# First norm of an encoder kernel: shift and scale through column-tiled TensorE, sums of squares from the feature copy of x

## The chip, the cores and the metric

The kernel runs on one core of a Trainium2 chip. The metric is the device time of one execution in microseconds (us): the median of three runs is 1181.94 us (1181.81 to 1183.28). Engines are written as in the profile: PE is TensorE (PEld its weight loads), DVE is VectorE, ACT is ScalarE, POOL is GpSimd, SP is SyncE, which issues the DMAs.

## The reference, cut to what matters

Two sequences of 256 tokens (one prompt, one sample) of width 1024 go through two encoder layers. Each layer begins with a norm whose shift and scale come from a conditioning vector `c`, one per sequence:

```python
c_act = jax.nn.silu(c)
mod = c_act @ w_ada[l] + b_ada[l]                  # 1024 -> 6 * 1024
shift_a, scale_a, gate_a, shift_f, scale_f, gate_f = split(mod)
h = rms_norm(x, g_attn) * (1.0 + scale_a) + shift_a
proj = h @ w_in                                    # 1024 -> 1184
...
```

All is fp32. Products of activations and weights are made in three passes: every operand is split into a high part that the fast fp32r product takes exactly and a low rest, and hi·hi, hi·lo and lo·hi are added up.

## The kernel before, in words

`x` lies in SBUF by features: eight tiles (`KD`) of 128 features by 512 tokens. The input projection of a layer is made in three column chunks (`CHUNKS`); the first, 512 columns of queries, takes for each feature tile k and each of four token tiles t one `product` of three matmuls (L687, L688, L693) into PSUM bank t. Weights come as slots of 128x1024 floats in a ring of four: SP loads one (`load_slot`, L524), ACT makes the high part (`split_hi`, L1243), POOL the low part (`lo_slot`, L600), PE waits for both (`slot`, L680).

In layer 0 the first chunk is special, since h is made while it runs. For each feature tile k DVE makes `xn` = x · scale · 1/rms (L1750, two sequences), ACT adds the shift and rounds to `h_hi` (L1300), DVE makes the rest `h_lo` (L1759), and PE then runs the twelve matmuls of tile k. What this needs is made just before and between:

- **The scale** by DVE: `scale_sum` (L1716) multiplies a tile of `w_ada`, transposed by the host so that output features lie on the partitions, by the silu of c spread over all partitions (`c_all`), and sums along the row; two passes per tile, one per sequence; `scale_end` (L1724) adds the bias and multiplies by the gain. Three tiles are done ahead, five inside the loop over k.
- **The shift** by PE: `shift_tile` (L813) loads eight 128x128 pieces of `w_ada` as weights and streams the two columns of `cact` through each, eight fp32 matmuls that appear as 16 rows; ACT adds the bias (`take_shift`, L1281). Tile k + 2 follows the products of tile k.
- **1/rms** from a second copy of x by tokens (`x_tok`, four loads L534): ACT squares and sums each row (`square_rows`), one square root, DVE inverts it (`root_inverse`), and PE spreads the inverse over all partitions (`norm_roots`, L703).
- `keep_warm` and `keep_warm_by_columns` are products of ones whose results nobody reads.

Order is fixed by hand: each engine runs its program in order, and waits on semaphores. SP issues the loads in the written order: ada and shift tiles, token rows, slots and x tiles alternate (L536 to L573). The ring of `ada_raw` has four places and `load_ada` waits for the reader of four tiles ago. In the attention of layer 0, PE already makes two of the modulation vectors in another way, `stream_products` and `stream_select` (L1045 to L1069): four column groups of 32 columns of the array, each with a piece of c as weights (`c_pad`), let 256 columns of `w_ada` stream; a second product with `sel` adds the four groups up.

Of the kernel before, what the change touches and what calls it, by code (L numbers as in the profile page):

```python
# [252 lines left out]
def encoder_kernel(nc, x_t, x_rows, c_t, c_rows, w_slots, shift_slots, ada_slots, params, g_qk, g_fin, tables, q_table, ident_d, y_t):  # L253
    ctx = ExitStack()
    with ctx:
# [53 lines left out]
        scale1 = put("scale1", [P, KD])  # L309
# [24 lines left out]
        shift0 = put("shift0", [P, KD, SLOT], at=at_act)  # L334
# [4 lines left out]
        x_tok = put("x_tok", [P, TT, D_MODEL], at=at_proj)  # L339
# [6 lines left out]
        sel = scale1[:, 0:NSEQ]  # L346
# [43 lines left out]
        shift0_landed = [sem(f"shift0_landed{k}") for k in range(KD)]  # L390
        shift_full = sem("shift_full")
        shift_done = sem("shift_done")
# [3 lines left out]
        rows_landed = [sem(f"rows_landed{t}") for t in range(TT)]  # L396
# [112 lines left out]
        def _(sp):  # L509
            def load_ada(n_vec, kt):  # L510
# [3 lines left out]
                if K_PE <= before < K_PE + N_PE:  # L514
                    sp.wait_ge(ada_streamed, before - K_PE + 1)
                else:
                    sp.wait_ge(ada_used, ADA_RING + before + 1 - (N_PE if before >= K_PE else 0))
# [9 lines left out]
            def load_shift(k):  # L527
                sp.dma_start(shift0[:, k, :], shift_slots[k]).then_inc(shift0_landed[k], 16)
# [4 lines left out]
            def load_rows(t):  # L533
                sp.dma_start(x_tok[:, t, :], x_rows[:, t, :]).then_inc(rows_landed[t], 16)  # L534

# [3 lines left out]
            load_ada(0, 0)  # L539
            sp.dma_start(par[:, 0, 0:PC_FIRST], params[:, 0, 0:PC_FIRST]).then_inc(par_first_landed, 16)  # L540
            load_shift(0)
            load_ada(0, 1)
            load_rows(0)
            load_slot(0)
            load_rows(1)
            load_ada(0, 2)
            load_rows(2)
            load_rows(3)
            load_shift(1)
            load_x(0)  # L550
            load_ada(0, 3)
            load_shift(2)
            load_slot(1)
            load_x(1)
            load_ada(0, 4)
            load_shift(3)
            load_slot(2)
            load_ada(0, 5)
            load_shift(4)
            load_x(2)  # L560
            load_ada(0, 6)
            load_shift(5)
            load_slot(3)
            load_ada(0, 7)
            load_shift(6)
# [3 lines left out]
            load_x(3)  # L569
            load_shift(7)  # L570
# [17 lines left out]
        def _(pool):  # L588
# [5 lines left out]
            pool.wait_ge(c_ready, 1)  # L594
# [79 lines left out]
        def _(pe):  # L674
# [138 lines left out]
            def shift_tile(j):  # L813

                pe.wait_ge(shift0_landed[j], 16)
                if j >= 2:
                    pe.wait_ge(shift_done, j - 1)
# [1248 lines left out]
def _pack(inp):  # L2066
# [16 lines left out]
    for n in STREAMED:  # L2083
        ada[n] = by_rows[ORDER[n]]
# [67 lines left out]
```

## Time and profile before

| what | us |
|---|---|
| median of three runs | 1181.94 (1181.81 to 1183.28) |
| the profiled execution | 1182.05 |
| its span in the trace | 1180.1 |
| PE busy | 1147.2 (97%) |
| DVE busy | 747.7 (63%) |
| POOL busy | 580.4 (49%) |
| ACT busy | 507.9 (43%) |

The span runs from the first to the last instruction of the trace; 1.95 us of the execution lie around it. A share of busy time is a mean over stages. Matmuls are pipelined, so their busy times overlap a little: the distance from one start to the next is what a matmul costs in a row of them. A matmul of plain fp32 appears as two rows.

### The profile page before, as it was taken

To read this page: it belongs to the slowest core of one execution; us is meant where nothing else is said; L and a number is where in the kernel's file an instruction comes from. 1 tells how busy PE (TensorE), PEld (TensorE's weight loads), DVE (VectorE), ACT (ScalarE), POOL (GpSimd) and SP (SyncE) were. 2 spreads that over 40 slices of the span, in tenths; PEclk is the share of its full clock that TensorE was granted. 3 is DMA by queue.
4 is the path that set the end of the run, shared out by engine and by line. 5 is a ranking of instruction groups with operands and counts; after the bars stand their busy time and mean duration, and the time that the engine had idled before them with its cause. 6 is when DMAs were issued, how large, how long until landed. Compare 5 with 4: busy or idle time off the path is not lost.

```text
span 1180.1 us, 18741 instructions
## 1 busy us (share of the span) xinstructions
PE 1147.2 (97%) x6264; PEld 955.4 (81%) x6264; DVE 747.7 (63%) x1466; ACT 507.9 (43%) x922; POOL 580.4 (49%) x783
## 2 busy tenths in 40 slices
PE   9999999999999999998999999999999999999996
PEld 6897677898888887787898966799888888888886
DVE  5888666767767777688666687746774133312445
ACT  5345764354422344133444567535443134423442
POOL 2482342645555355536766324244555445454462
PEclk9999999999999999998999999999999999999998
DMA  9843620424455444554433221022433222332222
GB/s 347 322 159 122 220 73 19 161 72 161 160 174 201 165 143 173 196 179 160 149 119 108 72 72 37 19 72 82 145 131 108 96 85 95 99 107 89 89 89 72
DMA packets 44123, 151.68 MB, mean 129 GB/s; under 512 B 5138, under 2 KB 7954, under 8 KB 44052
## 3 DMA queue, kind: packets, MB, share of 16 engines
q1 hardware_dynamic: 44052, 150.77, 36.8%
q8 instruction: 40, 0.66, 0.2%
q14 instruction: 31, 0.25, 0.1%
HBM read 148.65 MB, written 2.10 MB: 128 GB/s over the span
## 4 chain that ended last, share of the span: by engine, by line
PE 35%; issue 31%; POOL 21%; POOLq 11%; DVE 1%; DVEq 0%; ACT 0%; ACTq 0%
POOL w_lo L600 21%; PE ps L687 11%; PE ps L688 11%; PE ps L693 11%; POOLq L602 7%; POOLq L660 2%; POOLq L658 1%; PE ps L819 1%; PE ps L808 1%; PE ps L788 0%; DVE ada_prod L1716 0%; PE ps L796 0%; DVE x L1655 0%; POOLq L613 0%; DVE h_lo L1759 0%
## 5 line engine op out<-in xcount | busy, mean ns | idle before, releaser
L600 POOL TENSOR_TENSOR w_lo<-w_raw,w_hi 128x256 fp32r<-128x256 f32 x712 | 540.4, 789 | 478.0 <-ACT w_hi L1243 445.6
L687 PE MATMUL ps<-h_hi,w_hi 128*128 128x512 f32 (+1 forms) x864 | 318.0, 368 | 5.7 <-POOLq L603 5.6
L688 PE MATMUL ps<-h_lo,w_hi 128*128 128x512 f32 (+1 forms) x864 | 317.1, 367 | 0.0
L693 PE MATMUL ps<-h_hi,w_lo 128*128 128x512 f32 (+1 forms) x864 | 316.7, 367 | 0.0
L1243 ACT CAST w_hi<-w_raw 128x1024 fp32r<-128x1024 f32 x178 | 183.4, 1048 | 197.4 <-PE ps L687 196.8
L2006 DVE SCALAR_TENSOR_TENSOR u_sb<-ps,par,u_sb 128x510 f32<-128x510 f32 x176 | 131.8, 749 | 110.5 <-ACT u_sb L1448 96.5
L687 PEld LDWEIGHTS ps<-h_hi,w_hi 128*128 128x128 f32 x864 | 163.8, 190 | 33.2 <-POOLq L603 6.8
L693 PEld LDWEIGHTS ps<-h_hi,w_lo 128*128 128x128 f32 x864 | 163.9, 190 | 26.7
L688 PEld LDWEIGHTS ps<-h_lo,w_hi 128*128 128x128 f32 x864 | 163.9, 190 | 26.0
L687 PE MATMUL ps<-a_hi,w_hi 128*128 128x512 f32 (+1 forms) x400 | 147.0, 367 | 4.1 <-DVEq L1703 4.1
L693 PE MATMUL ps<-a_hi,w_lo 128*128 128x512 f32 (+1 forms) x400 | 146.2, 365 | 0.0
L688 PE MATMUL ps<-a_lo,w_hi 128*128 128x512 f32 (+1 forms) x400 | 146.1, 365 | 0.0
L1538 DVE SCALAR_TENSOR_TENSOR ada_prod<-ada_raw,ps 128x512 f32<-128x512 f32 x192 | 124.2, 684 | 7.8 <-issue 0.9
L1448 ACT ACTIVATE u_sb<-ps,par 128x512 f32<-128x512 f32 x88 | 66.9, 773 | 92.9 <-PE ps L693 92.9
L1701 DVE SCALAR_TENSOR_TENSOR x<-ps,mod,x 128x256 f32<-128x256 f32 x96 | 42.1, 480 | 101.9 <-PE ps L693 100.7
L687 PEld LDWEIGHTS ps<-a_hi,w_hi 128*128 128x128 f32 x400 | 75.9, 190 | 18.6 <-issue 6.5
L1452 ACT ACTIVATE sil<-u_sb 128x512 f32<-128x512 f32 x44 | 27.8, 632 | 135.3 <-DVEq L2011 135.3
L693 PEld LDWEIGHTS ps<-a_hi,w_lo 128*128 128x128 f32 x400 | 75.8, 190 | 12.1
L688 PEld LDWEIGHTS ps<-a_lo,w_hi 128*128 128x128 f32 x400 | 75.8, 189 | 11.8
L687 PE MATMUL ps<-w_hi,h_hi 128*128 128x512 f32 (+2 forms) x192 | 67.1, 350 | 1.1 <-DVE h_lo L1759 0.9
L693 PE MATMUL ps<-w_hi,h_lo 128*128 128x512 f32 (+2 forms) x192 | 66.2, 345 | 0.0
L688 PE MATMUL ps<-w_lo,h_hi 128*128 128x512 f32 (+2 forms) x192 | 66.0, 344 | 0.0
(181 smaller groups left out, 1496.1 us busy)
## 6 DMA issues: line engine op xcount, KB each, us to landing
w_raw<-w_slots SPq DMA_DIRECT2D x178, 512.0 KB, 3.5
ada_raw<-ada_slots SPq DMA_DIRECT2D x88, 512.0 KB, 4.0
shift<-shift_slots SPq DMA_DIRECT2D x8, 512.0 KB, 12.8
x_tok<-x_rows SPq DMA_DIRECT2D x4, 512.0 KB, 9.9
x<-x_t SPq DMA_DIRECT2D x4, 512.0 KB, 13.8
y_t<-x SPq DMA_DIRECT2D x3, 512.0 KB, 2.9
y_t<-x SPq DMA_DIRECT2D x1, 256.0 KB, 2.9
y_t<-x SPq DMA_DIRECT2D x2, 128.0 KB, 2.7
```

Of the source, the lines that this page charges most:

```text
L600: nc.gpsimd.tensor_tensor(w_lo[:, j, c], w_raw[:, j, c], w_hi[:, j, c].bitcast(F32), ALU.subtract)
L602: nc.gpsimd.drain()
L660: nc.gpsimd.drain()
L687: hh = mm(out, stat[0], mov[0], start=first, stop=False)
L688: hl = mm(out, stat[0], mov[1], start=False, stop=False)
L693: return mm(out, stat[1], mov[0], start=False, stop=last)
L1243: nc.scalar.copy(w_hi[:, j, :], w_raw[:, j, :]).then_inc(hi_done, 1)
L1448: A(u_sb[:, e, half, :], ps[:, bank(key), :], ACT.Identity, bias=par[:, L, bass.ds(ft + PC_CB, 1)], scale=par[:, L, bass.ds(ft + (PC_CW + ...
L1452: A(sil[:, e, :], u_sb[:, e, 1, :], ACT.Silu).then_inc(sil_ready, 1)
L1538: V.scalar_tensor_tensor(out=ada_prod[:, 512 * s:512 * s + 512], in0=ada_raw[:, q % 4, 512 * t:512 * t + 512], scalar=1.0, in1=ps[:, 6 + s ...
L1701: V.scalar_tensor_tensor(out=xs, in0=ps[:, bank(key), c], scalar=gate, in1=xs, op0=ALU.mult, op1=ALU.add)
L2006: V.scalar_tensor_tensor(out=u3[:, :, dst:dst + SEQ - 1], in0=p3[:, :, src:src + SEQ - 1], scalar=par[:, L, bass.ds(at + (PC_CW + tap * 2 ...
```

## The change

Both vectors of the first norm go through PE in the column-tiled way. A tile j now needs two loads (`first_raw` and `ada_raw`), holding the first and the second half of the input features, each with 256 columns: 128 of the shift and 128 of the scale. `columns(j)` runs eight products in four column groups, ACT copies the 256 columns to SBUF (`take_columns`), `column_sums(j)` adds the four groups with two products, and ACT makes scale and shift of the tile (`take_vectors`). DVE's `scale_sum` and `scale_end` are gone. The squares are taken by ACT from the feature copy (`square_x`), DVE adds the eight tiles, PE sums over partitions by a product with ones, and ACT makes 1/rms as exp(-0.5 ln). The copy by tokens and its four loads (2 MB) are gone. Copies of c go to DVE. The products of ones that followed the first shift tile are gone.

```diff
 # SP
+            def load_first(j):
+                sp.dma_start(first_raw[:, j, :], first_slots[j]).then_inc(first_landed[j], 16)
+                load_ada(0, j)
...
             sp.dma_start(ident[:], ident_d).then_inc(ident_landed, 16)
             sp.dma_start(par[:, 0, 0:PC_FIRST], params[:, 0, 0:PC_FIRST]).then_inc(par_first_landed, 16)
+            load_x(0)
             load_slot(0)
+            for q in range(1, KD // 2):
+                load_x(q)
+            load_first(0)
+            load_first(1)
             load_slot(1)
+            load_first(2)
+            load_first(3)
             load_slot(2)
...
 # PE
             pe.wait_ge(const_ready, 1)
-            keep_warm(8, 5)
+            keep_warm(6, 5)
...
+            def columns(j):
+                b = 4 + j % 2
+                pe.wait_ge(first_landed[j], 16)
+                pe.wait_ge(ada_landed[j % 4], 16 * (j // 4 + 1))
+                if j >= 2:
+                    pe.wait_ge(vector_done, j - 1)
+                for r in range(2):
+                    raw = first_raw[:, j, :] if r == 0 else ada_raw[:, j % 4, :]
+                    for g in range(4):
+                        last = mm(ps[32 * g:32 * g + 32, b, 0:2 * P], c_pad[:, 4 * r + g, :], raw[:, g * 2 * P:(g + 1) * 2 * P],
+                                  start=r == 0, stop=r == 1)
+                last.then_inc(columns_full, 1)
+
+            def column_sums(j):
+                b = 4 + j % 2
+                pe.wait_ge(columns_taken, j + 1)
+                for f in range(2):
+                    at = 2 * P + f * NSEQ
+                    last = mm(ps[:, b, at:at + NSEQ], part_sb(j)[:, f * P:f * P + P], sel, start=True, stop=True)
+                last.then_inc(vector_full, 1)
+
+            pe.wait_ge(c_padded, 1)
+            columns(0)
+            pe.wait_ge(sq0_summed, 1)
+            for s in range(NSEQ):
+                mm(ps[:, 6 + s, 0:SEQ], ones[:], sq0[:, 0, s * SEQ:(s + 1) * SEQ], start=True, stop=True).then_inc(sums0_full, 1)
+            column_sums(0)
+            columns(1)
+            pe.wait_ge(c_rows_ready, NSEQ)
...
                         for t in range(TT):
+                            if t == 2:
+                                if k == 0:
+                                    column_sums(1)
+                                if k + 2 < KD:
+                                    columns(k + 2)
...
                         if k + 2 < KD:
-                            shift_tile(k + 2)
+                            column_sums(k + 2)
 # ACT
+            square_x(0)
+            split_hi(0, 0)
+            for q in range(1, KD // 2):
+                square_x(q)
+            take_columns(0)
+            for s in range(NSEQ):
+                sums = ps[:, 6 + s, 0:SEQ]
+                act.wait_ge(sums0_full, s + 1)
+                A(sums, sums, ACT.Ln, bias=eps[:], scale=1.0 / D_MODEL)
+                nc.scalar.drain()
+                A(sums, sums, ACT.Exp, scale=-0.5).then_inc(roots_full, 1)
+            act.wait_ge(scale_bias_ready, 1)
+            take_vectors(0)
+            first_hi(0)
+            take_columns(1)
+            for k in range(KD - 1):
+                take_vectors(k + 1)
+                first_hi(k + 1)
+                if k in (0, 1, 3, 5):
+                    split_hi(0, {0: 1, 1: 2, 3: 3, 5: 4}[k])
+                if k == 4:
+                    prepare(ACT.Sqrt)
+                if k + 2 < KD:
+                    take_columns(k + 2)
 # DVE
+            for q in range(KD // 2):
+                dve.wait_ge(sq0_ready, q + 1)
+                for k in (2 * q, 2 * q + 1):
+                    if k > 0:
+                        V.tensor_tensor(sq0[:, 0, :], sq0[:, 0, :], sq0[:, k, :], ALU.add)
+                        V.drain()
+            dve.sem_inc(sq0_summed, 1)
...
             for k in range(KD):
+                dve.wait_ge(vector_done, k + 1)
...
-                if 1 <= k < KD - 2:
-                    for s in range(NSEQ):
-                        scale_sum(k + 2, s)
-                    scale_end(k + 2)
```

Three places show how instructions move. First PE from the rows of c (L808 before, L788 now) to the first product of the loop. Before (`shift_105` is the shift tile, the products of ones are `ones`):

```order
L808 MATMUL ps<-c_row,ident 128x512 x3
L819 MATMUL ps<-cact,shift_105 128x2 [waits shift0_landed0,c_ready]
L819 MATMUL ps<-cact,shift_105 128x2 x7
L796 MATMUL ps<-ones 64x256 x8
L799 MATMUL ps<-ones 32x512 x8
L788 MATMUL ps<-ones 128x128 x4
L707 MATMUL ps<-ident,rstd 128x128 [waits rstd_ready]
```

Now (`ada_prod` as an input is `c_pad` at L802 and the copied columns at L812; `sq_109` is `sq0`):

```order
L788 MATMUL ps<-c_row,ident 128x512 x3
L802 MATMUL ps<-first_raw,ada_prod 32x256 [waits ada_landed0,first_landed0,c_padded]
L802 MATMUL ps<-first_raw,ada_prod 32x256 x3
L802 MATMUL ps<-ada_raw,ada_prod 32x256 x4
L819 MATMUL ps<-sq_109,ones 128x256 [waits sq0_summed]
L819 MATMUL ps<-sq_109,ones 128x256
L812 MATMUL ps<-sel_t,ada_prod 128x2 [waits columns_taken]
L812 MATMUL ps<-sel_t,ada_prod 128x2
L802 MATMUL ps<-first_raw,ada_prod 32x256 [waits ada_landed1,first_landed1]
```

The 20 products of ones are gone, and between the rows of c and the loop every group of products waits for a load, for DVE or for ACT.

Second, PE inside feature tile k = 1 of the loop, from its second token tile on, now (before, the eight L819 of the shift tile stood in one piece behind the fourth token tile):

```order
L685 MATMUL ps<-w_hi,h_lo 128x512
L802 MATMUL ps<-first_raw,ada_prod 32x256 [waits vector_done,ada_landed3,first_landed3]
L802 MATMUL ps<-first_raw,ada_prod 32x256 x3
L802 MATMUL ps<-ada_raw,ada_prod 32x256 x4
L679 MATMUL ps<-w_hi,h_hi 128x512 [waits h_ready]
L680 MATMUL ps<-w_lo,h_hi 128x512
L685 MATMUL ps<-w_hi,h_lo 128x512
L679 MATMUL ps<-w_hi,h_hi 128x512 [waits h_ready]
L680 MATMUL ps<-w_lo,h_hi 128x512
L685 MATMUL ps<-w_hi,h_lo 128x512
L812 MATMUL ps<-sel_t,ada_prod 128x2 [waits columns_taken]
L812 MATMUL ps<-sel_t,ada_prod 128x2
```

The columns of tile 3 now stand in the middle of tile 1's products, and their sums behind these products, with a wait for ACT's copy.

Third, ACT around the loop's first two tiles, now (L1278 is `take_columns`, L1284 and L1286 `take_vectors`, L1296 `first_hi`, L1241 `split_hi`):

```order
L1278 COPY ada_prod<-ps 128x256 [waits columns_full]
L1284 ACTIVATE mod<-ps,part,par 128x2 [waits vector_full]
L1286 ACTIVATE mod<-ps,par 128x2
L1296 ACTIVATE h_hi<-xn,mod 128x256 [waits xn_ready] x2
L1241 CAST w_hi<-w_raw 128x1024 [waits raw_landed1,slot_free]
L1278 COPY ada_prod<-ps 128x256 [waits columns_full]
```

The copy of the next columns stands behind the rounding of h and behind a weight slot's cast; before, ACT had no copy here, and PE's shift tiles waited only for a place.

## Rows read from the trace of the kernel before

**Rows 1.** Busy time by stage: us, busy per engine, PEclk, DMA share, GB/s.
```profile
24.86:61.08 36.22, 35.20 (x192) 30.20 (x193) 29.80 (x57) 15.12 (x30) 17.67 (x24) 0.95 0.81 314
61.08:210.00 148.92, 145.91 (x1053) 115.94 (x1052) 112.44 (x202) 85.72 (x227) 65.57 (x88) 1.00 0.36 122
```
**Rows 2.** Waits (total us, times, longest): PE's from 61 to 210, POOL's from 20 to 110.
```profile
PE ps L997 <- DVE prob L1929: 0.8, 1, 0.8
...
POOL w_lo L600 <- ACT w_hi L1243: 32.9, 6, 11.5
```
**Rows 3.** Timeline of PE to the loop's first product (start, us, what).
```profile
1.06 3.79 PE L788 MATMUL ps<-ones 128*128 128x128 f32 x16 [1.06 <-POOLq L591]
4.78 7.19 PE L808 MATMUL ps<-c_row,ident 2*128 2x512 f32 x8
21.04 1.16 PE L788 MATMUL ps<-ones 128*128 128x128 f32 x8
24.89 0.47 PE L687 MATMUL ps<-w_hi,h_hi 128*128 128x512 f32 x1
```
**Rows 4.** Loads of half a MB: issues (timeline), and each one's us to landing.
```profile
4.30 0.51 SPq L524 DMA_DIRECT2D w_raw<-w_slots  x1
5.35 0.68 SPq L518 DMA_DIRECT2D ada_raw<-ada_slots  x1
...
w_raw<-w_slots SPq DMA_DIRECT2D x1, 512.0 KB, 8.5
ada_raw<-ada_slots SPq DMA_DIRECT2D x1, 512.0 KB, 10.0
```
**Rows 5.** Timeline of PE in one feature tile of the loop, first product to the next tile's.
```profile
41.27 0.48 PE L687 MATMUL ps<-w_hi,h_hi 128*128 128x512 f32 x1
...
44.12 1.84 PE L819 MATMUL ps<-cact,shift 128*128 128x2 f32 x16
45.82 0.49 PE L687 MATMUL ps<-w_hi,h_hi 128*128 128x512 f32 x1
```
**Rows 6.** PE's clock: the stretch 36 to 40, and a product inside it.
```profile
36.00:40.00 4.00, 4.00 (x15) 3.25 (x13) 3.71 (x7) 1.68 (x3) 2.24 (x3) 0.57 1.04 397
...
37.14 0.63 PE L688 MATMUL ps<-w_lo,h_hi 128*128 128x512 f32 x1
```
**Rows 7.** Timeline of DVE: xn of two neighbouring feature tiles.
```profile
40.97 0.86 DVE L1750 SCALAR_TENSOR_TENSOR xn<-x,mod,ps 128x256 f32<-128x256 f32 x2
45.59 0.87 DVE L1750 SCALAR_TENSOR_TENSOR xn<-x,mod,ps 128x256 f32<-128x256 f32 x2
```
**Rows 8.** Timeline of PE in the attention: column-tiled products L1058, their sums L1067.
```profile
117.16 1.07 PE L1058 MATMUL ps<-ada_raw,ada_prod 128*32 128x256 f32 x16 [0.56 <-DVEq L1898]
121.01 0.51 PE L1067 MATMUL ps<-scale,ada_prod 128*128 128x2 f32 x4
121.45 1.08 PE L1016 MATMUL ps<-prob_t,va 128*64 128x256 f32 x8
122.46 1.07 PE L1058 MATMUL ps<-ada_raw,ada_prod 128*32 128x256 f32 x16
123.46 1.13 PE L983 MATMUL ps<-ka_t,q_t 64*128 64x256 f32 x8
```
**Rows 9.** ACT's groups by shape: busy us, mean ns of one, idle before.
```profile
L1243 ACT CAST w_hi<-w_raw 128x1024 fp32r<-128x1024 f32 x178 | 183.4, 1048 | 197.4 <-PE ps L687 196.8 <-issue 0.4
L1183 ACT ACT_TABLE_LOAD x7 | 9.0, 1283 | 0.1
L1417 ACT COPY ada_prod<-ps 128x256 f32<-128x256 f32 x8 | 3.1, 390 | 0.0
L1344 ACT ACTIVATE junk<-ps 128x256 f32<-128x256 f32 x8 | 3.1, 384 | 3.5 <-PE ps L693 3.1
L1284 ACT ACTIVATE mod<-ps,par 128x2 f32<-128x2 f32 x8 | 2.1, 263 | 17.1 <-PE ps L819 17.0
```
**Rows 10.** DVE's group of adds of 512 columns: busy us, mean ns, idle before.
```profile
L1678 DVE TENSOR_TENSOR ssum<-ssum,sq_x 128x512 f32<-128x512 f32 x16 | 14.5, 905 | 8.2 <-ACT sq_x L1211 6.0 <-issue 2.2
```

More of the change, by code:

```diff
@@ L389, in encoder_kernel @@
         c_landed = sem("c_landed")
[L390 to L392 removed]
+        first_landed = [sem(f"first_landed{k}") for k in range(KD)]
+        columns_full = sem("columns_full")
+        columns_taken = sem("columns_taken")
+        vector_full = sem("vector_full")
+        vector_done = sem("vector_done")
+        scale_bias_ready = sem("scale_bias_ready")
         par_first_landed = sem("par_first_landed")
@@ L395, in encoder_kernel @@
         x_landed = [sem(f"x_landed{q}") for q in range(KD // 2)]
-        rows_landed = [sem(f"rows_landed{t}") for t in range(TT)]
+        sq0_ready = sem("sq0_ready")
+        sq0_summed = sem("sq0_summed")
+        sums0_full = sem("sums0_full")
         row_ready = sem("row_ready")
@@ L1735, in _ @@
-            V.drain()
-            for k in range(2):
-                scale_end(k)
-            for s in range(NSEQ):
-                scale_sum(2, s)
-            scale_end(2)
-            for s in range(NSEQ):
-                root_inverse(0, s)
-            for s in range(NSEQ):
-                dve.wait_ge(roots_full, s + 1)
+            V.memset(c_pad, 0.0)
+            dve.wait_ge(ident_landed, 16)
+            V.tensor_reduce(out=sel, in_=ident[:].rearrange("p (j c) -> p c j", j=4)[:, 0:NSEQ, :], op=ALU.add, axis=AX_X)
@@ new lines, in _ @@
+            V.drain()
+            dve.wait_ge(c_ready, 1)
+            V.tensor_copy(c_pad[:, :, 0:NSEQ], cact[:])
+            V.drain()
+            dve.sem_inc(c_padded, 1)
+            dve.wait_ge(par_first_landed, 16)
+            V.tensor_scalar(scale_bias, par[:, 0, PC_BADA + SCALE_A * KD:PC_BADA + (SCALE_A + 1) * KD], 1.0, None, ALU.add)
+            V.drain()
+            V.tensor_tensor(scale_bias, scale_bias, par[:, 0, PC_GATTN:PC_GATTN + KD], ALU.mult)
+            V.drain()
+            dve.sem_inc(scale_bias_ready, 1)
@@ new lines, in _ @@
+            for q in range(KD // 2):
[3 more added lines that the diff above has]
+                        V.tensor_tensor(sq0[:, 0, :], sq0[:, 0, :], sq0[:, k, :], ALU.add)
+                        V.drain()
+            dve.sem_inc(sq0_summed, 1)
+            for s in range(NSEQ):
+                dve.wait_ge(rows_full, s + 1)
+                V.tensor_copy(c_all[:, s, :].rearrange("p (b c) -> p b c", b=2), ps[:, 2 * s:2 * s + 2, :])
+                V.drain()
+                dve.sem_inc(c_rows_ready, 1)
@@ L2082, in _pack @@
     by_rows = by_rows.reshape(DEPTH, N_MOD, KD, P, SLOT)
+    ada[0] = first_tiles[1]
     for n in STREAMED:
@@ L2131, in _pack @@
     ins = {
-        "x_t": x_t, "x_rows": x_rows, "c_t": c_t, "c_rows": cs, "w_slots": slots.reshape(DEPTH * SLOTS, P, SLOT),
-        "shift_slots": shift, "ada_slots": ada,
+        "x_t": x_t, "c_t": c_t, "c_rows": cs, "w_slots": slots.reshape(DEPTH * SLOTS, P, SLOT),
+        "first_slots": first_tiles[0], "ada_slots": ada,
         "params": np.concatenate(par, -1), "g_qk": np.broadcast_to(gqk, (P, *gqk.shape)),
```

156 lines of the change are left out of this document (37 added, 119 removed).

## The prediction, made before the changed kernel ran

> **What bounds the kernel now.** I read the busy times by stage first, then the waits, then the timeline of each engine in the first 61 us, the only place that the change touches. The reader is to see three things. Behind the first chunk PE is the bound and waits for almost nothing: from 61 to 210 us it is busy 145.9 of 148.9 us, its longest single wait is 0.8 us, and POOL, which feeds it weights, sits idle 32.9 us from 20 to 110 us for casts that in turn wait for PE [rows 1, 2]. So what the first chunk ends earlier or later should reach the end of the kernel nearly whole. Second, the loop of the first chunk starts at 24.89 us and ends at 61.08 us, where the first product of the second chunk starts: 36.2 us [rows 1, 3]. Third, in the loop a feature tile costs PE 2.85 us for its twelve products and 1.70 us for the shift tile (41.27 to 44.12 to 45.82) [rows 5], and DVE, with two passes over a scale tile in each, turns over in the same 4.62 us (40.97 to 45.59) [rows 7]. There PE and DVE are equally tight, and taking work from DVE alone would gain little.
>
> **The change part by part.** *The start.* All of x, one slot and two halves of the first tile go ahead, seven loads of half a MB. Before, the fifth such load (a slot) landed at 4.30 + 8.5 = 12.8 us and the seventh (an ada tile) at 5.35 + 10.0 = 15.35 us [rows 4]. I take the same curve of bytes against time: the last of x at 12.8, the first tile complete at 15.35. The last square (as long as a cast of that size, 1.05 us [rows 9]) ends at 13.9, the last two adds on DVE, 0.9 us each [rows 10], at about 15.9, before they are needed.
>
> PE has nothing from the end of the c rows (4.78 + 7.19 = 12.0 us [rows 3]) to 15.35. It is then at half speed, as it was all along before: the products of ones cost 3.79/16 = 0.24 us a row at 1 us but 1.16/8 = 0.145 us in the run that begins at 21.04 [rows 3]; I take it that it stays at half speed until the loop. Column-tiled products cost 1.00 us (122.46 to 123.46) and their sums 0.44 us (121.01 to 121.45) at full speed [rows 8], 2.0 and 0.88 at half. So columns(0) ends at 17.35. The two products with ones have 256 columns each; a 512-column one cost 7.19/4 = 1.8 us at half speed [rows 3], so these cost 0.9: 18.25 and 19.15; column_sums(0) ends at 20.0. ACT follows: Ln and Exp of 128x256 from PSUM at 0.38 us each [rows 9] plus about 0.15 for the drain between them (an estimate), first sequence 18.3 to 19.2, second 19.25 to 20.2. Then two small activations of 0.26 us [rows 9] and a drain, 20.85; xn 0.47 us (half of the pair of 0.86, and its pipeline) [rows 7]; h_hi 0.5; h_lo 0.47; with 0.05 us of semaphore at each hop the first product comes at **22.5 us, 2.4 earlier**. If PE were at full speed from 15.35 on, the same chain gives 21.1, 3.8 earlier; if the first tile landed 2 us later, 24.5, 0.4 earlier. The first end needs a clock that rises without the removed products of ones, so I stay with 22.5.
>
> *The loop.* Per feature tile with columns PE spends twelve products at 0.23, 2.76 us, 0.09 extra behind each of two interruptions (a first product takes 0.32 instead of 0.23 to the next start, within the 2.85 of [rows 5]), and 1.00 + 0.44 for columns and sums [rows 8]: 4.38 us where PE alone had 4.55 and DVE 4.62. Six such tiles are 26.3 us, the last two 2 x 2.8 = 5.6, and column_sums(1), which stands in tile 0, 0.5: 32.4 us.
>
> Do DVE and ACT keep up? DVE now has two xn and two h_lo per tile, about 2 us, and stops being tight. The added wait is PE's for ACT's copy ahead of column_sums(k + 2). Behind it on PE are all products of the next tile. From the end of column_sums(k + 1) ACT and DVE run: 0.05 + two vectors and drain 0.67, xn and the first h_hi up to 1.8, the second h_hi 2.2, a cast of 1.05 where a slot is due [rows 9], the copy 0.39 [rows 9]: 3.7 us with a cast, 2.65 without. PE meanwhile has 1.47 + 1.00 + 1.47 = 3.94 us of work, so it doesn't wait, with two exceptions. In tile 0 column_sums(1) comes only after the first six products, and PE has 2.47 us of work against 3.7: a wait of 1.2 us. In tile 4 a table load of 1.28 us and its dummy 0.2 [rows 9] take the cast's place: 4.15 against 3.94, 0.2 us. If every hop were free the loop would be 32.4; if each of six tiles waited 0.5 us more, 36.8. The hops are taken from rows, so I take 32.4 + 1.4 = **33.8 us, 2.4 less than 36.2**.
>
> *What costs nothing.* The loads of the loop: 1 MB per tile and half a slot are 1.3 MB, 4.2 us at the 314 GB/s that the stage had on average [rows 1], and at its 397 GB/s where it is full [rows 6] 3.3 us, against 4.38 us; the tiles run ahead by two at the start. If loads fell behind, PE would wait at columns(k). SP's waits for the ring of ada are now for columns done four tiles ago; behind them are slots, and slot 4, the first of chunk two, is issued once columns(3) are done near 30 us, over 20 us before it is needed. The copies of c (now DVE's) lie between 15.9 and 18.5, before its first xn. POOL's work is the same, with 32.9 us of idle as cover [rows 2].
>
> **Sum.** Against the profiled execution of 1182.05 us (0.1 over the median): 1182.05 - 2.4 - 2.4 = 1177.3 us. About 0.2%, 2.4 us, is what a measurement of this kernel can tell from no change.
>
> **A rule that speaks against it.** Around the column-tiled products in the attention the trace shows no lost time where nothing else is waited for: L1016 starts at 121.45 and lasts 1.08, L1058 follows at 122.46, and L983 1.00 us later [rows 8]. The Trainium skill, page "TensorEngine Tiling (Array Packing)", section "Key Properties", says that a change of tiling mode, unlike a change of tile, drains TensorE; by that rule each of the eight column groups would cost more than its rows. The rows of the attention hold two such changes each at the price that I use, so I add nothing.
>
> **The rivals.**
> *The array's switch costs.* The one L1058 that stands behind idle time, 0.56 us [rows 8], could hold a switch rather than the wait for DVE that it is put down to. At 0.56 us for each of eight groups the time is 1177.3 + 4.5 = 1181.8. Against it is the group at 122.46 with none. Chance 0.03. It is the case that the page's rule above would make.
> *A stretch at half clock inside the loop.* Before, it happened once: in 36 to 40 us the granted clock was 0.57, products took 0.63 us [rows 6], 0.43 start to start, eight of them, 8 x 0.20 = 1.6 us; it came right after a shift tile of two-column products and two waits for DVE. The sum has no such stretch in the new loop, so these 1.6 us are part of the 2.4 that the loop gains. With one, 1178.9; with two, 1180.5. For it: idle PE from 12 to 15, and the wait of 1.2 us in tile 0. Chance 0.18 (0.05 for two).
> *A faster start.* Full speed from 15.35 (1175.9), and no wait in tile 0 (1174.7), or a first tile that lands 1 us sooner (1173.7). Chance 0.15.
> *The loop follows the chain, not PE.* If each pass from sums through ACT, DVE, ACT to the copy takes 0.5 to 1 us longer than I have it, six tiles wait for it and the time is 1180 to 1182. For it: the chain has six hops in each tile, 3.7 against 3.94. Chance 0.07.
> *Slower: the clock stays down.* PE was busy from 1.06 to 12 us, and its products of c rows, on two partitions, were still at half speed [rows 3]. It was at full speed only after the column-wise products of ones that the change removes. If the new mixture of narrow columns and products doesn't raise the clock, each feature tile costs twelve products at 0.43, 5.2, plus 2.9: 8.1 us instead of 4.4. Each such tile costs 3.7 us more: with one of them the time is 1181.0, from two on (1184.7) the kernel is slower by over 0.2%, and with the whole loop it is over 1200. Against it: in 36 to 40 us dense products of this loop brought the clock back by themselves [rows 6]. Chance 0.04.
>
> **How the numbers follow.** The forecast of 1177.3 keeps 0.53, with its own range 1176 to 1178.6. Faster by over 0.2% (below 1179.6) takes the forecast, the faster start and one stretch at half clock: 0.53 + 0.15 + 0.13 = 0.81. Within 0.2%: two stretches, the chain, the switch: 0.05 + 0.07 + 0.03 = 0.15. Slower: 0.04. For 8 in 10 the range goes from 1174.0 (half of the faster starts) to 1180.6 (two stretches).
>
> **What would show it.** Right: the loop's first product near 22.5 us; the 128x416 products of chunk two starting near 56.3 us instead of 61.08; 4.4 us from tile to tile; one wait of about 1.2 us in tile 0 before the sums; behind that, PE waits as before. Wrong: columns(0) starting well after 15.4; products of 0.63 us over much of the loop; a wait for ACT's copy in every tile; PE waiting for POOL or loads after the first chunk, so that the gain is given back.

## The result, and the profile after

The changed kernel takes 1174.66 us (median of four runs, 1172.76 to 1175.35) beside 1182.09 us for the kernel before in the same job: a ratio of 0.9929 with a 95% interval of 0.9911 to 0.9947. Faster, by 8.4 us (6.3 to 10.5) by the ratio; the medians themselves lie 7.4 us apart. Put on the 1181.94 us shown before, the ratio gives 1173.5 us; the forecast was 1177.3 with a range from 1174.0. The sign was right, and so was the mechanism in the first chunk; a gain behind it was missing. The profiled execution took 1172.76 us, the fastest of the four; its span is 1170.6.

Busy time by stage of the kernel after (start, loop, 148 us behind it; columns as in [rows 1]):

```profile
0.00:21.44 21.44, 16.30 (x60) 8.63 (x60) 10.54 (x18) 12.53 (x19) 4.10 (x10) 1.00 0.86 329
21.44:54.93 33.49, 32.78 (x220) 23.29 (x221) 13.72 (x33) 20.19 (x46) 16.47 (x27) 1.00 0.87 332
54.93:203.00 148.07, 144.95 (x1044) 114.90 (x1043) 111.12 (x200) 84.61 (x226) 62.43 (x84) 1.00 0.33 118
```

The loop of the first chunk takes 33.45 us instead of 36.2 [rows 1]; DVE is busy 13.7 us in it instead of 29.8, ACT 20.2 instead of 15.1. Behind it PE is as full as before, 144.95 of 148.07 us. (The clock column says 1.00 at the start, though columns(0) takes 1.86 us there, from 14.46 to 16.32, and the same eight products 1.00 us in the loop. For the start I therefore go by how long a product takes.)

PE's timeline of the kernel after, from the first tile to the first product of the second chunk:

```profile
4.07 7.16 PE L788 MATMUL ps<-c_row,ident 2*128 2x512 f32 x8
14.46 1.08 PE L802 MATMUL ps<-first_raw,ada_prod 128*32 128x256 f32 x8 [3.23 <-DMA ada_raw<-ada_slots]
16.32 2.08 PE L819 MATMUL ps<-sq,ones 128*128 128x256 f32 x4
18.19 0.85 PE L812 MATMUL ps<-sel_t,ada_prod 128*128 128x2 f32 x4
21.48 0.47 PE L679 MATMUL ps<-w_hi,h_hi 128*128 128x512 f32 x1 [0.80 <-DVE h_lo L1761]
22.94 0.50 PE L812 MATMUL ps<-sel_t,ada_prod 128*128 128x2 f32 x4
23.37 0.64 PE L802 MATMUL ps<-first_raw,ada_prod 128*32 128x256 f32 x8
24.37 0.50 PE L679 MATMUL ps<-w_hi,h_hi 128*128 128x512 f32 x1
26.71 0.61 PE L812 MATMUL ps<-sel_t,ada_prod 128*128 128x2 f32 x4 [0.67 <-ACT ada_prod L1278]
...
54.93 0.35 PE L679 MATMUL ps<-w_hi,h_hi 128*128 128x416 f32 x1
```

The loop's first product comes at 21.48 us, 3.4 earlier than before (24.89, [rows 3]); the second chunk starts at 54.93 instead of 61.08, 6.15 earlier. The span is 9.5 us shorter: 3.3 us more are gained behind the first chunk, where the change leaves PE's program as it was. (It drops one DVE reduction of 0.10 us there, in the attention of layer 0, so the first 61 us are not quite the only place that it touches.)

ACT's timeline of the kernel after, the four squares (the wait of each for its load in brackets):

```profile
6.76 1.06 ACT L1273 ACTIVATE sq<-x 128x1024 f32<-128x1024 f32 x1 [1.43 <-DMA x<-x_t]
9.21 1.06 ACT L1273 ACTIVATE sq<-x 128x1024 f32<-128x1024 f32 x1 [0.17 <-DMA x<-x_t]
10.48 1.06 ACT L1273 ACTIVATE sq<-x 128x1024 f32<-128x1024 f32 x1 [0.21 <-DMA x<-x_t]
11.78 1.06 ACT L1273 ACTIVATE sq<-x 128x1024 f32<-128x1024 f32 x1 [0.24 <-DMA x<-x_t]
```

With a weight slot between the first and the second, the loads arrive one every 1.2 to 1.3 us, and the last of x is there at 11.8 us, where the forecast had 12.8.

**Where the rest is.** Behind the first chunk the two traces run in step, product for product and within 0.3 us, up to 470 us. They part at two places. Near 473 us before loses 1.9 us, 0.3 of them in a longer wait of PE and 1.6 in products at half clock; from 549 to 555 us it loses another 1.25, at half clock for longer than after. By stage, before:

```profile
470.00:480.00 10.00, 7.92 (x29) 6.09 (x28) 6.15 (x18) 2.09 (x2) 6.66 (x10) 0.83 0.55 194
546.00:560.00 14.00, 10.73 (x35) 8.63 (x36) 11.45 (x17) 4.60 (x6) 10.34 (x11) 0.76 0.53 179
```

The seventh number is the granted clock; after has 1.00 and 0.88 at the same places of its program (465 to 475 and 540 to 554 us).

Three theories were put to the test. **A:** the gain is the path of the first stage, through the column-tiled shift and scale; the later half-clock stretches are a matter of the execution. **B:** the later stretches depend on when the waits before them come, so an earlier first chunk removes them in a fixed way. **C:** the gain comes from 2 MB fewer loads, the dropped token copy.

### The profile page after: what moved, and what is told of

Read it like the earlier page. It is cut to its first block, busy times and chain, and to the rows that moved or that the text cites. A ratio compares the mean times of both kernels' runs of the same rounds, so it can differ in the third digit from the quotient of the medians.

```text
span 1170.6 us, 18673 instructions
## 1 busy us (share of the span) xinstructions
PE 1134.4 (97%) x6248; PEld 939.8 (80%) x6248; DVE 731.0 (62%) x1436; ACT 512.6 (44%) x936; POOL 578.1 (49%) x783
## 4 chain that ended last, share of the span: by engine, by line
PE 35%; issue 31%; POOL 20%; POOLq 11%; DMA 1%; DVE 1%; ACT 0%; SPq 0%; DVEq 0%; ACTq 0%
POOL w_lo L592 20%; PE ps L679 12%; PE ps L685 11%; PE ps L680 11%; POOLq L594 7%; POOLq L652 2%; POOLq L650 1%; DMA ada_raw<-ada_slots 1%; PE ps L802 1%; DVE x L1670 0%; POOLq L605 0%; PE ps L812 0%; POOLq L590 0%; ACT w_hi L1241 0%; SPq L540 0%
## 5 line engine op out<-in xcount | busy, mean ns | idle before, releaser
L1241 ACT CAST w_hi<-w_raw 128x1024 fp32r<-128x1024 f32 x178 | 183.3, 1048 | 195.4 <-PE ps L679 194.7
```

What stands on the lines that cost most here:

```text
L1241: nc.scalar.copy(w_hi[:, j, :], w_raw[:, j, :]).then_inc(hi_done, 1)
```

## Experiments

The times of runs are medians. The kernel before had 1182.46 us (17 runs), 1183.06 (19) and 1181.17 (17) in the three jobs. At the end a table has the first chunk and the rest of all traces.

### The two halves of the change alone

norm_only is the kernel before with the new sums of squares; shift and scale stay as they were:

```diff
-                square_rows(t)
+                square_x(q)
...
+                        V.tensor_tensor(sq0[:, 0, :], sq0[:, 0, :], sq0[:, k, :], ALU.add)
...
-                        norm_roots(0, s)
+                        mm(ps[:, 6 + s, 0:SEQ], ones[:], sq0[:, 0, s * SEQ:(s + 1) * SEQ], start=True, stop=True).then_inc(sums0_full, 1)
```

> The kernel before with one part of the change alone: sums of squares from the feature copy (ACT squares, DVE adds, product with ones, Ln and Exp), token copy and its 2 MB of loads dropped, x in the places of the token rows; shift by the eight-piece products and scale by DVE as before. Theory A (the gain comes from shift and scale leaving DVE and the thin products): DVE has seven adds of 0.7 to 0.9 us more ahead of the loop, so the first product comes 1 to 4 us later than 24.9, the loop stays at 35 to 36 us; time 1182 to 1186. Theory C (the 2 MB of loads less and the earlier x make the gain): first product at 22 to 23, time 1176 to 1179.

Measured: 1186.58 us, ratio 1.0034 (1.0021 to 1.0047): slower by 4 us. PE's timeline of norm_only at the end of the start:

```profile
23.93 1.13 PE L825 MATMUL ps<-sq,ones 128*128 128x256 f32 x4 [1.21 <-DVEq L1745]
24.89 1.84 PE L814 MATMUL ps<-cact,shift 128*128 128x2 f32 x16
28.76 0.77 PE L682 MATMUL ps<-w_hi,h_hi 128*128 128x512 f32 x1 [2.02 <-DVE h_lo L1764]
29.32 0.63 PE L683 MATMUL ps<-w_lo,h_hi 128*128 128x512 f32 x1
```

DVE makes two tiles of the scale, then seven adds, 5.82 us for the last six of them, one behind the other, and only then the third tile of the scale. PE waits 1.21 us for the adds and 2.02 us for h_lo, and the first product comes 3.9 us later than before. The loop took 37.4 us, with products at half clock in two places, where 35 to 36 were expected. With fewer loads the kernel is slower: C falls.

columns_only is the changed kernel with 1/rms from the token copy again:

```diff
-                act.wait_ge(x_landed[q], 16)
-                A(sq0[:, 2 * q:2 * q + 2, :], x[:, 2 * q:2 * q + 2, :], ACT.Square).then_inc(sq0_ready, 1)
+                act.wait_ge(rows_landed[t], 16)
+                A(x_tok[:, t, :], x_tok[:, t, :], ACT.Square, accum_out=st_o[:, 0, t:t + 1])
...
+                norm_roots(0, s)
```

> The changed kernel with the other part alone: shift and scale by column-tiled products, but 1/rms from the token copy as before (four more loads of half a MB, row sums on ACT, square root, spreading products). Theory A: 1/rms is ready before the first columns are, Ln, Exp and the product with ones are gone from the chain, so the first product comes at 20 to 21 us instead of 21.5; columns(2) wait 1 to 2 us for loads that come four transfers (5 us) later, the loop is 33.5 to 36 us; time within 2.5 us of the changed kernel, 1173 to 1178. Theory C: most of the gain is lost, 1179 to 1183.

Measured: 1172.57 us, ratio 0.9923 (0.9903 to 0.9942): as fast as the whole change (1174.7 in the same job; the two intervals overlap), with 2 MB more to load. PE's timeline of columns_only:

```profile
14.25 1.08 PE L807 MATMUL ps<-first_raw,ada_prod 128*32 128x256 f32 x8 [2.73 <-DMA ada_raw<-ada_slots]
16.12 1.77 PE L704 MATMUL ps<-ident,rstd 128*128 128x128 f32 x8
17.73 0.51 PE L817 MATMUL ps<-sel_t,ada_prod 128*128 128x2 f32 x4
20.64 0.47 PE L684 MATMUL ps<-w_hi,h_hi 128*128 128x512 f32 x1 [1.41 <-DVE h_lo L1755]
```

Its first product is 0.8 us ahead of the change's: root, inverse and the spreading of the roots are done while ACT takes the columns, where the change needs Ln and Exp behind PE's sums. So all of the gain is the columns'. The new norm costs about 4 us where DVE still has the scale to make, and beside the columns about 0.8 us of the start, by one trace of each.

### The same kernels again

No edit: the kernel after and the kernel before, two more traces of each.

> The changed kernel once more, for a second trace and more times. Theory A (6.1 us of the gain lie in the first stage, the rest between the two profiled executions is chance: the later stretches at half clock, 3.4 us each, of which the first trace of before had four and that of the change two, 1.6 us apiece): the first product at 21.5 us and the 128x416 products at 54.9 again within 0.3; behind that the distance to the trace of before changes only by steps of about 1.6 us at half-clock stretches, and their number or place is not the same as in the first trace; median of the times 1174 to 1176.5. Theory B (the earlier start itself removes the two later stretches, a fixed gain of 3 us behind the first stage): again two later stretches at the same places of the program, 9 us in every pair of executions, median near 1173.

> The kernel before once more, one look. Theory A: the first product at 24.9 and the 128x416 products near 61.1 if the loop holds one half-clock stretch again, near 59.5 if it holds none; behind that the same length as in the trace shown but for steps of 1.6 us per stretch at half clock, in another number or at other places. Theory B: the same four later stretches at the same places.

> The changed kernel a third time, beside late_start and best on the same chip: about 1174.7 us. First chunk over at 54.9 to 56.5 us, depending on a half-clock stretch at the loop's start, which one of two looks had. By theory A and B alike 1115.7 to 1116.9 us from there to the end of the span, one stretch behind the wait near 541 and none behind those near 467 and 612; if stretches come there too, their absence was chance and up to 3 us of the measured 8 are luck of the executions that were profiled.

> The kernel before a third time: 1182 us, first chunk over at 61 to 63 us, 1118.4 to 1120.6 us from there to the end of the span. If the two or three more us behind the first chunk belong to the kernel, stretches come behind at least two of the waits near 474, 549 and 624; if they are chance, this look can fall to 1116.

Measured: after 1174.7 us (ratio 0.9939, 0.9924 to 0.9954) and 1175.54 (0.9939, 0.9921 to 0.9957); before 1185.55 and 1183.6 in one run each. PE's timeline of after_third at the start of the loop, to be read beside that of after above:

```profile
17.75 0.50 PE L812 MATMUL ps<-sel_t,ada_prod 128*128 128x2 f32 x4
21.23 0.77 PE L679 MATMUL ps<-w_hi,h_hi 128*128 128x512 f32 x1 [1.97 <-DVE h_lo L1761]
22.22 0.63 PE L685 MATMUL ps<-w_hi,h_lo 128*128 128x512 f32 x1
25.55 0.50 PE L679 MATMUL ps<-w_hi,h_hi 128*128 128x512 f32 x1
```

Here PE was at full speed by 17.75 us (sums in 0.50 instead of 0.85), waited 1.97 us for h_lo, and went back to half: the first six products take 0.63 to 0.77 instead of 0.39 to 0.47, and the loop takes 34.9 us instead of 33.45, 1.4 more. after_again shows the same, the first trace of after doesn't: there the sums still cost 0.85 at 18.19, and the wait is 0.80. So the first chunk ends at 56.25 and 56.11 instead of 54.93 us. All three traces of before have such a stretch in the loop too, one or two of them at changing places, and end the chunk at 61.08, 63.10 and 61.42; the 63.10 of before_again, with two, was in neither expected case. The later stretches of after_again stand at the same two places as those of after, near 212 and 543 us, which its expectation gave to theory B.

The third traces show that the later stretches are not always the same. By stage, before_third:

```profile
470.00:480.00 10.00, 7.95 (x28) 6.10 (x27) 6.43 (x20) 2.10 (x2) 6.93 (x10) 0.83 0.53 181
546.00:560.00 14.00, 10.45 (x40) 8.54 (x41) 11.44 (x17) 4.50 (x6) 10.59 (x10) 0.88 0.49 172
618.00:628.00 10.00, 8.31 (x34) 6.57 (x33) 6.54 (x15) 4.06 (x9) 5.20 (x7) 0.83 0.41 141
```

and after_third, at the same places of the program:

```profile
465.00:475.00 10.00, 8.25 (x36) 6.52 (x36) 7.21 (x21) 3.16 (x3) 6.51 (x10) 1.00 0.54 184
540.00:554.00 14.00, 11.54 (x44) 9.37 (x45) 11.36 (x18) 4.61 (x6) 10.32 (x12) 0.88 0.52 178
612.00:622.00 10.00, 8.71 (x35) 7.16 (x36) 6.78 (x16) 4.18 (x9) 4.18 (x5) 0.83 0.33 107
```

Three stages have a granted clock below 1.00 before, two after. The stretch near 612 came back in this trace of the changed kernel, which the expectation called the case in which part of the gain is luck; the one near 474 didn't.

### The loop without DVE's scale

no_loop_scale is the kernel before without the scale products of tiles 3 to 7 in the loop, so the scale of these tiles comes out as if their weights were zero:

```diff
+            V.memset(part[:], 0.0)
+            V.drain()
...
-                    for s in range(NSEQ):
-                        scale_sum(k + 2, s)
+                    dve.wait_ge(ada_landed[(k + 2) % 4], 16 * ((k + 2) // 4 + 1))
+                    dve.sem_inc(ada_used, 1)
```

> Before with DVE's products and sums of the scale tiles 2 to 7 left out of the loop (their scale comes out as if its tile were zero; the sums on PE, the shift, and everything else stay). It tests the sentence of the prediction that taking work from DVE alone would gain little. If PE alone needs 4.55 us a tile (theory A), the loop takes 34 to 35.5 us instead of 36.2, a gain of 0.7 to 2.2 us, of which 1.6 could be the half-clock stretch at 36 us; so with the shift products' 1.70 against 1.00 + 0.44 us the larger part of the 2.7 us of the loop is PE's. If DVE was the bound of the loop and PE only filled its time, the tiles fall well below 4.5 us and the loop to 33 us or less, as much as the whole change gives.

(The expectation says tiles 2 to 7; tile 2's scale is made ahead of the loop and stayed.) Measured: 1178.0 us, ratio 0.9957 (0.9939 to 0.9975). PE's timeline, the first row of c, the loop's first product, two shift tiles, and the second chunk:

```profile
4.69 4.00 PE L808 MATMUL ps<-c_row,ident 2*128 2x512 f32 x8
22.88 0.47 PE L687 MATMUL ps<-w_hi,h_hi 128*128 128x512 f32 x1
34.85 1.84 PE L819 MATMUL ps<-cact,shift 128*128 128x2 f32 x16
39.42 1.84 PE L819 MATMUL ps<-cact,shift 128*128 128x2 f32 x16
56.22 0.35 PE L687 MATMUL ps<-w_hi,h_hi 128*128 128x416 f32 x1
```

A tile takes 4.57 us, what PE alone needs, as theory A has it; but the loop takes 33.34 us, below the 34 to 35.5 expected and as short as the change's 33.45. Of the 2.85 us to before, 1.55 are the stretch at 37 us that did not come, and 1.3 are DVE's lag, most of it in the first two tiles (5.09 and 5.18 us before, 4.54 and 4.57 here). In this one trace, taking the work from DVE alone, which the prediction held to be worth little, gives all that the change gives in the loop; whether the missing stretch belongs to the edit, one trace can't tell. The start is 2.0 us earlier for another reason: in this execution PE ran the rows of c at full speed (4.00 us for eight instead of 7.19, [rows 3]).

### Small edits to the start and the loop

warm_gap puts products of ones into PE's idle time ahead of columns(0):

```diff
+            keep_warm(6, 5)
             pe.wait_ge(c_padded, 1)
             columns(0)
```

> After with six products of ones (128x128, about 2.8 us at half speed) on the idle PE between the rows of c and columns(0); nothing else moves. They wait for nothing that the columns wait for and end before the first tile lands at 14.4 us. If the clock rises with what PE has done just before (theory A: columns and sums in the start ran at half speed only because PE had nothing dense before them), columns(0) cost 1.0 instead of 1.9 us and the products with ones 0.45 each instead of 1.0; then DVE's adds (end 15.65) set the norm: first loop product at about 20.0 instead of 21.5 us, 1.5 us less in all, about 1173.2. If the clock does not follow: first product at 21.5, time as after. If later half-clock stretches are tied to the time of the start (theory B), the offset behind 474 us changes by multiples of 1.6 us beyond the shift of the start; by theory A it does so only as often as in a second look at an unchanged kernel.

Measured: 1173.03 us, ratio 0.9928 (0.9902 to 0.9955). PE's timeline of warm_gap:

```profile
11.05 2.93 PE L780 MATMUL ps<-ones 128*128 128x128 f32 x12
14.35 1.08 PE L802 MATMUL ps<-first_raw,ada_prod 128*32 128x256 f32 x8 [0.36 <-DMA ada_raw<-ada_slots]
16.13 1.13 PE L820 MATMUL ps<-sq,ones 128*128 128x256 f32 x4
17.10 0.50 PE L812 MATMUL ps<-sel_t,ada_prod 128*128 128x2 f32 x4
20.70 0.47 PE L679 MATMUL ps<-w_hi,h_hi 128*128 128x512 f32 x1 [2.10 <-DVE h_lo L1762]
```

The clock rose inside columns(0), in the first trace of after inside columns(1); the sums of squares cost 1.0 us instead of 1.9 and the columns' sums start 1.1 us earlier. Of these 0.8 reach the first product, half of what was expected: behind them Ln and Exp, the vectors and DVE's passes follow one another as before. The half-clock stretch at the loop's start did not follow, though the wait for h_lo is as long as in after_third.

sums_early takes away the wait in tile 0 (26.71, 0.67 us):

```diff
+                            if t == 1 and k == 0:
+                                column_sums(1)
...
-                                if k == 0:
-                                    column_sums(1)
```

> After with the sums of the second tile's columns moved in front of the second token tile of tile 0 instead of the third; ACT's copy of them is done at 21.2 us, so nothing waits for it there, and ACT and DVE have 1.4 us more for the next copy. The wait of 0.67 us of the sums for ACT in tile 0 goes: loop 32.8 instead of 33.45 us, 0.65 us less in all, about 1174.0, the first product unmoved at 21.5. If that wait is a cover for something else (a transfer of the fourth tile, DVE), PE waits at columns(3) or for h_lo instead and the time stays.

Measured: 1175.64 us, ratio 0.9939 (0.9916 to 0.9961): no gain. The wait is gone, and the distance to after shrinks by 0.85 us where it stood (from 2.44 to 1.59 us in step with after's products). But in this execution PE was still at half speed when the loop began, and until about 26.6 us; that cost 2.4 us, and the second chunk starts at 56.43. Slow products also give ACT more time for its copy, so 0.65 to 0.85 us is what the edit can be worth at most, and no trace without them shows it.

cols_warm adds warm_gap's line to columns_only.

> The kernel columns_only (1/rms still from the token copy, shift and scale by columns) with the same six products of ones in PE's gap before columns(0). There the first loop product stood at 20.6 us, with columns(0) at 1.9 us and the roots' products at 1.6 us, both at half speed, one after the other on the way to the sums. At full speed they cost 1.0 and 0.9: first product at 19.0 to 19.3 us, 1.4 to 1.7 us less than columns_only, about 1171. If the clock does not follow: as columns_only, 1172.6. By theory C (fewer bytes make the gain) it stays behind after; by theory A it is the fastest of all.

Measured: 1173.08 us, ratio 0.9924 (0.9898 to 0.9950), no better than columns_only. PE's timeline of cols_warm:

```profile
17.18 0.51 PE L817 MATMUL ps<-sel_t,ada_prod 128*128 128x2 f32 x4
20.09 0.47 PE L684 MATMUL ps<-w_hi,h_hi 128*128 128x512 f32 x1 [0.43 <-DVE h_lo L1756]
23.66 0.64 PE L807 MATMUL ps<-first_raw,ada_prod 128*32 128x256 f32 x8 [1.61 <-issue]
```

The sums and the first product come 0.55 us earlier, and in tile 0 PE then stands 1.6 us ahead of the third tile's columns, whose second load is issued at 9.31 us and lands 14.3 us later (the wait is 0.57 us in columns_only). With the token copy, loads are what the start of the loop has left to wait for.

best joins warm_gap and sums_early, and moves POOL's first split behind the squares:

```diff
-            square_x(0)
+            for q in range(KD // 2):
+                square_x(q)
             split_hi(0, 0)
-            for q in range(1, KD // 2):
-                square_x(q)
```

(The lines are ACT's: it is ACT's rounding of the slot that moves, and POOL's split, which waits for it, with it.)

> After with three small things together: the six products of ones in PE's gap (warm_gap: first product 0.8 us earlier), the sums of the second tile's columns one token tile earlier (sums_early: the wait of 0.67 us in tile 0 gone), and POOL's first split of a weight slot moved behind the squares, so that it doesn't run beside DVE's adds, which end at 15.65 us and were what warm_gap came to wait for. First product at 20.0 to 20.7, the second chunk's first product at 52.8 to 53.5 instead of 54.93, 1.4 to 2.1 us less than after, about 1172.7 to 1173.3, if no half-clock stretch falls into the start of the loop; with one, about 1174.5.

Measured: 1173.22 us (six runs, four of them 1172.9 to 1173.3), ratio 0.9933 (0.9915 to 0.9950), beside 1175.54 for after_third in the same job. The profiled execution is one of the other two, the slowest, 1177.97: columns(0) at half speed in spite of the products of ones, nine half-clock products in tile 0, second chunk at 57.40. The four agree with the expectation for executions without a stretch, but no trace shows one. columns_only, cols_warm, warm_gap and best lie within 0.7 us of each other, below what the medians can rank.

### The changed kernel, started late

late_start holds PE in products of ones for 6 us longer, so that the first chunk ends where it did before:

```diff
+            keep_warm(28, 5)
             pe.wait_ge(c_padded, 1)
             columns(0)
```

> After with 28 products of ones instead of none on PE between the rows of c and columns(0): PE is held until about 20.4 us, 6 us longer than the first tile needs, so that the loop starts and ends where the kernel before ended it, near 60 to 61 us. Nothing behind the first chunk is changed. It tells apart why the half-clock stretches behind PE's later waits were fewer with the change. Theory A (the gain is the path of the first stage, the later stretches belong to the layers): first product at 26.5 to 27.5, total about 1174.7 + 5.5 = 1180 us, and behind the first chunk still 1116 us to the end of the span as in after (1115.7 to 1116.9 in the six traces with columns). Theory B (the later stretches depend on the time at which the waits come): behind the first chunk 1118.4 to 1120.6 us as in the four traces without columns, total 1182 to 1185, with stretches behind the waits at about 474 or 624 us.

Measured: 1178.76 us (12 runs), ratio 0.9971 (0.9956 to 0.9987). First product at 25.75 (0.75 sooner than expected), then a half-clock stretch in tile 0, and the second chunk at 61.38 us, where the traces of before have 61.08 to 63.10. In this trace the whole gain of the first stage is undone, and the kernel is still 3.4 us (1.5 to 5.2) faster by the ratio, 2.4 by the medians. By stage, late_start:

```profile
470.00:480.00 10.00, 8.26 (x37) 6.54 (x36) 7.21 (x21) 2.96 (x3) 6.78 (x10) 1.00 0.51 174
546.00:560.00 14.00, 12.30 (x47) 9.99 (x48) 11.05 (x16) 4.85 (x7) 10.33 (x12) 0.88 0.51 169
618.00:628.00 10.00, 10.00 (x48) 8.42 (x49) 8.59 (x21) 4.79 (x11) 3.33 (x4) 1.00 0.33 105
```

At the same times before_third has three stretches and late_start one, the middle one. B falls. What differs at the first place is a wait of PE; its row in before_third:

```profile
473.33 0.47 PE L687 MATMUL ps<-a_hi,w_hi 128*128 128x512 f32 x1 [2.06 <-DVEq L1703]
473.87 0.54 PE L693 MATMUL ps<-a_hi,w_lo 128*128 128x512 f32 x1
474.21 0.63 PE L687 MATMUL ps<-a_hi,w_hi 128*128 128x512 f32 x1
```

and in late_start:

```profile
473.16 0.47 PE L679 MATMUL ps<-a_hi,w_hi 128*128 128x512 f32 x1 [1.74 <-DVEq L1719]
473.93 0.39 PE L679 MATMUL ps<-a_hi,w_hi 128*128 128x512 f32 x1
```

PE waits there for DVE to free a bank (its update of x stands behind four modulation passes): 2.06 to 2.10 us in the three traces of before, each followed by a stretch; 1.72 to 1.75 in no_loop_scale and in all nine traces with columns, none followed by one; 2.41 in norm_only, without one. So the longer wait goes with DVE's scale products in the loop: four traces have them and wait 2.06 to 2.41 us, ten don't and wait 1.72 to 1.75. Near 621 us the wait is 1.7 us in all traces, and a stretch follows in four of five without columns and in two of nine with them.

| trace | second chunk starts | from there to the end of the span |
|---|---|---|
| before, before_again, before_third | 61.08, 63.10, 61.42 | 1119.0, 1120.6, 1120.2 |
| norm_only, no_loop_scale | 66.15, 56.22 | 1118.9, 1118.4 |
| after, after_again, after_third | 54.93, 56.25, 56.11 | 1115.7, 1116.1, 1117.9 |
| columns_only, cols_warm | 54.09, 54.24 | 1116.7, 1115.8 |
| warm_gap, sums_early, best | 54.12, 56.43, 57.40 | 1116.0, 1116.9, 1117.2 |
| late_start | 61.38 | 1115.7 |

The right column splits, with 0.5 us between the groups, by whether shift and scale come by columns, and not by when the second chunk starts: no_loop_scale starts it at 56.22 and takes 1118.4, late_start at 61.38 and takes 1115.7. The means are 1119.4 and 1116.4 us, 3 us apart. Taken product by product, with the times of before, 1.3 of these lie at the first place, 1.3 between 587 and 637 us, and 0.4 near 215; around 550 the groups are alike. Without the stretch near 215 us, which thirteen of the fourteen traces have, and the one at the very end, which all have, the five have 2.6 stretches each and the nine 1.4, a long one counted as two. At 1.6 us apiece that is about 1.9 of the 3 us; the rest are waits that are some tenths longer. So theory A holds for the first chunk, but not behind it: there some 3 us stay with the changed kernel, whenever its second chunk starts. All nine kernels with columns are built from after and all five others from before, so that another part of the change, such as the reduction that is dropped, could carry them. Why DVE frees the bank 0.3 us sooner, and why the place near 621 is hit less often, was not found; no run took these waits away.

## Why the prediction was off

**What bounds the kernel: right, except for one sentence.** PE is the bound behind the first chunk, and the 6.15 us reach the end whole. That taking work from DVE alone would gain little is refuted: the loop without DVE's scale takes 33.34 us, and 1.3 of the 2.85 us that it gains are DVE's lag. The comparison of 4.55 and 4.62 us was made in one tile [rows 5, 7]; most of the lag lies in the first two.

**The start: right in its parts, 2.4 forecast, 3.4 measured.** The mis-sized term is the landing of the first tile, 15.35 by the curve of before's loads [rows 4], 14.46 measured; the loads come evenly, one in 1.3 us. That is 0.9 of the 1.0 us. Behind the landing the chain took 7.0 us, 7.15 by the forecast: columns(0) at half speed 1.86 for 2.0, both sums of squares 1.87 for 1.8, Ln and Exp 0.85 and 0.80 for 0.9. (The 0.15 us for the drain stood in no row; Ln, with its drain, takes 0.51 us to the start of Exp.) That PE stays at half speed until the loop held in the first trace up to about 20 us, inside columns(1), and in the two later ones up to about 17.6; that moved the first product by 0.25 us at most.

**The loop: right.** 33.45 for 33.8 us. A tile takes 4.42 to 4.46 for 4.38; tile 0 waits 0.67 for 1.2; the table load in tile 4 costs nothing visible, for 0.2.

**The stretch inside the loop: too rare at 0.18.** Two of three traces of after have one, at the loop's start, for 1.4 us, not 1.6. With it the first chunk ends at 56.1 to 56.25, so that the forecast of 56.3 is met by luck, since errors cancel: a start that is 1.2 us better, a loop that is 0.35 us better, and a stretch that wasn't in the sum.

**The step that failed** is the sum itself, "1182.05 - 2.4 - 2.4", with the claim that "what the first chunk ends earlier or later should reach the end of the kernel nearly whole". It reached the end, and 3 us came on top: the sum had no term behind the first chunk. The trace of before had shown half-clock stretches there, near 474 and from 549 to 555, behind waits of 2.1 us for DVE and 3.6 us for POOL; the prediction looked for the one in the loop [rows 6] and stopped. late_start measures the missing term nearly alone: 3.4 us (1.5 to 5.2), if its other executions end the first chunk where the traced one does. Added to the 4.8 of the forecast it makes 8.2 of the 8.4 us. What in the changed kernel shortens these later stages stays open.

**The rivals.** A switch of the array's tiling costs nothing here: from the sums at 22.94 over the columns at 23.37 to the next product at 24.37 there is no gap, 1.00 us for eight column-tiled products between full ones. The Trainium skill's rule that a change of mode drains TensorE ("TensorEngine Tiling (Array Packing)", "Key Properties") shows no price in these rows. The loop does not follow the chain. The clock does not stay down beyond the first tile. A faster start came about, by the earlier tile.

## What to carry to other kernels

Where PE is the bound, list every stretch of the trace in which products run at half clock, with the wait ahead of each, before summing a change: here a short one was worth 1.2 to 1.6 us, an execution had two to six behind the start, and about one fewer in the changed kernel made up some 2 of its 8 us. Judge which of two engines bounds a loop over all of its tiles, not in one, and take one engine's work away to see. When half of a change is at hand, time it alone: here the new norm, which reads less memory, cost more than it gave.

## What the runs showed of the hardware that was not expected

PE's clock in the same program differs from execution to execution. The rows of c took 7.16 to 7.19 us in twelve traces (1.2 GHz) and 3.82 and 4.00 in after_again and no_loop_scale (2.4 GHz), with the same instructions on PE ahead of them. In these two the granted clock fell to 0.50 at about 7.5 and 8 us, while PE, without a gap, was still on the last of these rows; in after_again the columns ran at half speed after the 6.6 us of idle that followed. The Trainium skill ("TensorE: Matmul & The Clock Gate", "Part 1: The HAM clock gate") says that the point at which the clock changes isn't tied to the kernel's start and varies between runs of one kernel; the traces agree, with full speed from about 17.5, 17.7 and 20 us in the three of after. A stretch can follow a wait of 1.7 us and stay away behind one of 2.4, so the wait's length alone doesn't decide in these traces. The kernel before took 1178.0 to 1186.3 us over the 53 runs of the three jobs; its three traces, 1182.1 to 1185.6 us, differ in part by the number and length of such stretches.
